# Expert rows: eight landing places for the second token tile, weighted sums shared by TensorE and VectorE, gates and routing in halves

**Profiler page.** How to read it: one execution, slowest core, us unless ns; L and a number is a source line. 1 busy time by engine, 2 the same in 40 slices (tenths; PEclk the granted TensorE clock), 3 DMA queues, 4 the chain that set the end, 5 groups by cost and what they waited for, 6 DMA issues and landing times.

```text
span 3014.1 us, 19121 instructions
## 1 busy us (share of the span) xinstructions
PE 1907.5 (63%) x6975; PEld 1221.4 (41%) x6975; DVE 2071.7 (69%) x2009; ACT 753.0 (25%) x887; POOL 933.0 (31%) x522
## 2 busy tenths in 40 slices
PE   6989999979878797899999979768700000000000
PEld 5877887767764345344444345654300000000000
DVE  5868888866769537333333344883599999999998
ACT  4767777746551103000000012220000000000000
POOL 0000000000000215011111111761148288888886
PEclk9999999989989899999999989569855555555555
DMA  6978999977378899999999997989979899999999
GB/s 247 350 271 321 396 360 362 363 260 277 138 279 304 356 421 370 422 421 422 422 421 422 412 375 282 361 315 393 357 292 415 294 398 422 422 401 422 422 419 376
DMA packets 160873, 1083.93 MB, mean 360 GB/s; under 512 B 17403, under 2 KB 25627, under 8 KB 32268
## 3 DMA queue, kind: packets, MB, share of 16 engines
q1 hardware_dynamic: 86844, 545.55, 46.5%
q0 software_dynamic: 73936, 537.17, 44.4%
HBM read 1080.51 MB, written 2.15 MB: 359 GB/s over the span
## 4 chain that ended last, share of the span: by engine, by line
PE 29%; DMA 25%; POOL 20%; DVE 15%; issue 6%; ACT 4%; SPq 0%; DVEq 0%; POOLq 0%; ACTq 0%
POOL row L1950 20%; DMA ring<-in_weights_dram 17%; PE ps L537 15%; PE ps L523 6%; DMA kv_mem<-in_weights_dram 5%; DVE resid L1502 3%; DVE w_lo L1350 3%; PE ps L528 3%; ACT w_hi L970 2%; DVE row L1476 2%; DMA work<-in_weights_dram 2%; PE ps L502 1%; DVE work L1408 1%; DMA row<-in_peer_u_dram,expert 1%; PE ps L805 1%
## 5 line engine op out<-in xcount | busy, mean ns | idle before, releaser
L1950 POOL DMA_INDIRECT row<-in_peer_u_dram,expert x256 | 411.8, 1609 | 1670.6 <-PE ps L537 903.6
L1476 DVE CUSTOM_DVE_ANT_0 row<-row,xn 128x2048 f32<-128x2048 f32 x256 | 585.1, 2290 | 475.3 <-PE ps L537 438.9
L1502 DVE SCALAR_TENSOR_TENSOR resid<-row,route,resid 128x2048 f32<-128x2048 f32 x256 | 601.7, 2350 | 100.4 <-PE ps L537 74.4
L1950 POOL DMA_INDIRECT row<-in_peer_v_dram,expert x256 | 517.4, 2021 | 347.8 <-DVE resid L1502 240.1
L1350 DVE TENSOR_TENSOR w_lo<-ring,w_hi 128x2048 fp32r<-128x2048 f32 (+2 forms) x196 | 436.2, 2228 | 119.6 <-ACT w_hi L970 80.4
L537 PE MATMUL ps<-ring,act 128*128 128x512 f32 (+1 forms) x1008 | 451.6, 599 | 30.7 <-DMA ring<-in_weights_dram 29.3
L970 ACT ACTIVATE w_hi<-ring 128x2048 fp32r<-128x2048 f32 (+2 forms) x196 | 366.1, 1868 | 191.9 <-DMA ring<-in_weights_dram 134.1
L537 PEld LDWEIGHTS ps<-ring,act 128*128 128x128 f32 x1008 | 191.1, 195 | 267.5 <-issue 209.8
L523 PE MATMUL ps<-w_hi,act_hi 128*128 128x512 f32 (+1 forms) x752 | 213.9, 407 | 17.5 <-ACT w_hi L970 12.4
L528 PE MATMUL ps<-w_lo,act_hi 128*128 128x512 f32 (+1 forms) x752 | 206.1, 396 | 2.3 <-DVE w_lo L1350 2.1
L523 PE MATMUL ps<-w_hi,act_lo 128*128 128x512 f32 (+1 forms) x752 | 205.4, 395 | 0.0
(11 more groups left out here) (202 smaller groups left out, 1923.6 us busy)
## 6 DMA issues: line engine op xcount, KB each, us to landing
ring<-in_weights_dram SPq DMA_DIRECT2D x326, 1024.0 KB, 7.4
resid<-in_weights_dram SPq DMA_DIRECT2D x56, 1024.0 KB, 7.0
kv_mem<-in_weights_dram SPq DMA_DIRECT2D x56, 1024.0 KB, 22.0
work<-in_weights_dram SPq DMA_DIRECT2D x30, 1024.0 KB, 20.4
hid<-in_weights_dram SPq DMA_DIRECT2D x12, 1024.0 KB, 9.8
ring<-in_weights_dram SPq DMA_DIRECT2D x14, 816.0 KB, 9.1
row<-in_peer_u_dram,expert POOLq DMA_INDIRECT x256, 9.0
kv_mem<-bias_rows SPq DMA_DIRECT2D x4, 1024.0 KB, 14.3
```

The source lines that it names most:

```text
L1476: e.tensor_tensor_reduce(out=rows[s][:, :], in0=rows[s][:, :], in1=xn[:, :], scale=1.0, scalar=0.0, op0=ALU.mult, op1=ALU.add, accum_out=h ...
L1502: e.scalar_tensor_tensor(resid[:, t, :], rows[s][:, :], route[:, t, j:j + 1], resid[:, t, :], ALU.mult, ALU.add).then_inc(*added_row.tick( ...
L1950: e.indirect_dma_start(rows[s][:, :], None, tables[which], bass.IndirectOffsetOnAxis(ap=expert[:, t, j:j + 1], axis=0)).then_inc(row_in[s] ...
```

**Old kernel.**

| | before |
|---|---|
| median of three runs | 3010.92 us |
| profiled execution, its own time | 3015.9 us |
| span of the profile | 3014.1 us |
| PE (TensorE matmul) busy | 1907.5 us (63%) |
| DVE (VectorE) busy | 2071.7 us (69%) |
| ACT (ScalarE) busy | 753.0 us (25%) |
| POOL (GpSimd) busy | 933.0 us (31%) |
| DMA moved | 1083.93 MB, mean 360 GB/s |

**Reference program.**

```python
def peer(xn, wq, subkeys, u, v):          # 8 heads, 128 x 128 experts, 16 chosen per head
    q = (xt @ wq).reshape(T, PEER_HEADS, 2, PEER_QDIM // 2)
    s1 = jnp.einsum('thd,nd->thn', q[:, :, 0], subkeys[0])
    s2 = jnp.einsum('thd,nd->thn', q[:, :, 1], subkeys[1])
    v1, i1 = lax.top_k(s1, PEER_TOPK)
    v2, i2 = lax.top_k(s2, PEER_TOPK)
    cand = (v1[..., :, None] + v2[..., None, :]).reshape(T, PEER_HEADS, PEER_TOPK * PEER_TOPK)
    sc, ci = lax.top_k(cand, PEER_TOPK)
    e1 = jnp.take_along_axis(i1, ci // PEER_TOPK, axis=-1)
    e2 = jnp.take_along_axis(i2, ci % PEER_TOPK, axis=-1)
    idx = e1 * PEER_NKEYS + e2
    gate = jax.nn.softmax(sc, axis=-1)
    h = jax.nn.gelu(jnp.einsum('cd,chkd->chk', xc, u[ic]))     # per chunk of 128 tokens
    return jnp.einsum('chk,chkd->cd', gc * h, v[ic])
# block: h = h + peer(rmsnorm(h, ffn_norm), ...); output: rmsnorm(h, final_norm)
```

**Modification.** Three places of the weights' ring become buffers of the gathers of tile 1 once the last weight unit is used, so that tile 1 has eight. ScalarE writes diagonal matrices with a slot's gates, and TensorE multiplies them with the v rows into four PSUM banks: 16 slots of tile 0 and 90 of tile 1 are summed there; `add_banks` adds the banks to the residual on VectorE. In tile 1 the order is 72 dots, then a sum and a dot by turns, then the other sums. Exponential, GELU and gates are made for 64 slots at a time. The table gives one more slot to each MLP panel and four more to each of the two `wo` panels of tile 1 (24 in all). Of the routing of tile 0 the second half moves into the qkv panels of tile 1, whose extra landing place is opened later in turn; of the routing of tile 1, 24 steps of the first half move into the last weight panel. Tile 0's final norm runs among the slots of tile 1.

```diff
+        rows += [ring[:, i, :] for i in range(RING)]
...
-                         ROUTE_LANDING: (first[1, ("qkv", 2)], first[1, ("kv",)]),
+                         ROUTE_LANDING: (first[1, ("wo", 0)], first[1, ("kv",)]),
...
-                slot_steps[name, u] = (u % 2) if name != ("qkv", 0) or u > 2 else 0
+                if name[0] in ("in", "out"):
+                    slot_steps[name, u] = int(u % 2 or u == 4)
+                elif name[0] == "wo":
+                    slot_steps[name, u] = 1
+                else:
+                    slot_steps[name, u] = (u % 2) if name != ("qkv", 0) or u > 2 else 0
...
+        AHEAD = HS + 8
+        PE_TILES = [[j for j in range(96, SLOTS) if j % 2], [j for j in range(SLOTS - 4) if j < SLOTS - AHEAD or j % 2]]
+        diag = [act32[:, k, :] for k in range(DK)]
+        PE_BANKS = [(0, 1, 2, 3), (4, 5, 6, 7)]
...
+        slot_order = [[(0, j) for j in range(SLOTS)] + [(1, j) for j in range(SLOTS)], [(0, j) for j in range(AHEAD)]]
+        for j in range(SLOTS):
+            slot_order[1] += [(1, j), (0, AHEAD + j)] if AHEAD + j < SLOTS else [(1, j)]
+        row_order = [(t, which, j) for t in range(TT) for which, j in slot_order[t]]
...
+        for n in range(len(row_order)):
+            s = min(range(NROWS if n >= 2 * SLOTS else NSPLIT + NLOW), key=lambda i: (-1 if row_last[i] is None else row_last[i]))
+            row_slot.append(s)
+            row_before.append(row_last[s])
+            row_turn.append(row_slot.count(s))
+            row_last[s] = n
...
+            for t in range(TT):
+                for j in PE_TILES[t]:
+                    row = row_tile(t, 1, j)
+                    q.wait_ge(*diag_made.at((t, j)))
+                    q.wait_ge(*row_landed(t, 1, j))
+                    for b, bank in enumerate(PE_BANKS[t]):
+                        if j == PE_TILES[t][0]:
+                            wait_free(bank)
+                        mm = e.matmul(ps[bank][:, :], diag[diag_no(t, j) % DK], row[:, b * BANK:(b + 1) * BANK],
+                                      start=j == PE_TILES[t][0], stop=j == PE_TILES[t][-1], **nochk)
+                    mm.then_inc(*pe_added.tick((t, j)))
...
+            def slot_weights(t, half):
+
+                cols = slice(half * HS, (half + 1) * HS)
+                q.wait_ge(*dotted.at((t, (half + 1) * HS - 1)))
+                q.wait_ge(*route_cut.at((t, half)))
+                e.activation(route[:, t, cols], route[:, t, cols], ACT.Exp).then_inc(*route_exp.tick((t, half)))
+                e.activation(hidden[:, t, cols], hidden[:, t, cols], ACT.Gelu_apprx_tanh).then_inc(
+                    *gelu_made.tick((t, half)))
...
+            def diagonals(t, tiles):
+
+                q.wait_ge(*used(1, ("wq", 1)))
+                for j in tiles:
+                    k = diag_no(t, j)
+                    if k >= DK:
+                        before = k - DK
+                        first_tiles = len(PE_TILES[0])
+                        q.wait_ge(*pe_added.at((0, PE_TILES[0][before]) if before < first_tiles
+                                               else (1, PE_TILES[1][before - first_tiles])))
+                    q.wait_ge(*gated.at((t, j // HS)))
+                    e.activation(diag[k % DK], ident, ACT.Copy, scale=route[:, t, j:j + 1]).then_inc(
+                        *diag_made.tick((t, j)))
...
-            slot_weights(1)
-            for t in range(TT):
-                q.wait_ge(*added_row.at((t, SLOTS - 1)))
-                e.activation(out_rows[t], resid[:, t, :], ACT.Square, accum_out=ms[:, t:t + 1]).then_inc(
-                    *out_squared.tick(t))
-                q.wait_ge(*out_squared.at(t))
-                e.activation(rs[:, t:t + 1], ms[:, t:t + 1], ACT.Sqrt, scale=1.0 / D, bias=eps_col).then_inc(
-                    *rooted.tick(("out", t)))
+            diagonals(0, PE_TILES[0])
+            slot_weights(1, 0)
+            out_square(0)
+            diagonals(1, [j for j in PE_TILES[1] if j < HS - 8])
+            slot_weights(1, 1)
+            diagonals(1, [j for j in PE_TILES[1] if j >= HS - 8])
+            out_square(1)
...
+            def slot_dot(t, j):
+                row = row_tile(t, 0, j)
+                q.wait_ge(*row_landed(t, 0, j))
+                e.tensor_tensor_reduce(out=row[:, :], in0=row[:, :], in1=xn[:, :], scale=1.0, scalar=0.0, op0=ALU.mult,
+                                       op1=ALU.add, accum_out=hidden[:, t, j:j + 1]).then_inc(*dotted.tick((t, j)))
...
+                e.tensor_tensor(route[:, t, cols], route[:, t, cols], hidden[:, t, cols], ALU.mult).then_inc(
+                    *gated.tick((t, half)))
...
+            def slot_sum(t, j):
+                row = row_tile(t, 1, j)
+                q.wait_ge(*row_landed(t, 1, j))
+                q.wait_ge(*gated.at((t, j // HS)))
+                if added[t]:
+                    q.wait_ge(*added_row.at(added[t]))
+                e.scalar_tensor_tensor(resid[:, t, :], row[:, :], route[:, t, j:j + 1], resid[:, t, :],
+                                       ALU.mult, ALU.add).then_inc(*added_row.tick((t, j)))
+                added[t] = t, j
+
+            def add_banks(t):
+
+                q.wait_ge(*pe_added.at((t, PE_TILES[t][-1])))
+                q.wait_ge(*added_row.at(added[t]))
+                for b, bank in enumerate(PE_BANKS[t]):
+                    at = resid[:, t, b * BANK:(b + 1) * BANK]
+                    e.tensor_tensor(at, ps[bank][:, :], at, ALU.add).then_inc(*added_row.tick(("banks", t, b)))
+                added[t] = "banks", t, 3
...
             def slots(t):
-                yield from slot_dots(t)
-                slot_gates(t)
-                yield from slot_sums(t)
-
-            first_routing, first_slots = routing(0), slots(0)
-
-            def route_steps(n):
+
+                for which, j in slot_order[t]:
+                    if which == 0:
+                        slot_dot(t, j)
+                        yield 0, j
+                        if j == HS + 7:
+                            slot_gates(t, 0)
+                    elif j not in PE_TILES[t]:
+                        slot_sum(t, j)
+                        yield 1, j
+                    if (which, j) == (1, HS - 4 if t else 6):
+                        slot_gates(t, 1)
+
+            first_slots = slots(0)
+            first_routing, last_routing = ([route_half(t, half) for half in range(2)] for t in range(TT))
...
-                        route_steps(80 if u == 0 else 12)
+                        if u == 0:
+                            route_steps(0, SLOTS)
...
+                        if t:
+                            route_steps(1, 3)
...
+                    if t and u >= 4:
+                        for _ in range(6):
+                            next(last_routing[0], None)
...
+            for which, j in slots(1):
+                for _ in range(4):
+                    next(last_routing[1], None)
+                if (which, j) == (0, 24):
+                    add_banks(0)
+                if (which, j) == (0, 96):
+                    final(0)
+                if (which, j) == (1, SLOTS - 4):
+                    add_banks(1)
+            final(1)
...
-            for n in range(2 * TT * SLOTS):
-                t, which, j = n // (2 * SLOTS), n // SLOTS % 2, n % SLOTS
-                s, before = n % NROWS, n - NROWS
+            for n, (t, which, j) in enumerate(row_order):
+                s, before = row_slot[n], row_before[n]
                 q.wait_ge(*chosen.at((t, j // HS)))
-                if before < 0:
-                    q.wait_ge(*unit_used.at(T1 - 1))
-                elif before // SLOTS % 2 == 0:
-                    q.wait_ge(*dotted.at((before // (2 * SLOTS), before % SLOTS)))
+                if before is None:
+                    q.wait_ge(*(unit_used.at(T1 - 1) if s < NSPLIT + NLOW else used(1, ("wq", 1))))
                 else:
-                    q.wait_ge(*added_row.at((before // (2 * SLOTS), before % SLOTS)))
+                    bt, bwhich, bj = row_order[before]
+                    read = dotted if bwhich == 0 else pe_added if bj in PE_TILES[bt] else added_row
+                    q.wait_ge(*read.at((bt, bj)))
                 e.indirect_dma_start(rows[s][:, :], None, tables[which], bass.IndirectOffsetOnAxis(
                     ap=expert[:, t, j:j + 1], axis=0)).then_inc(row_in[s], 16)
```

More of the change, by code:

```diff
@@ L404, in build @@
         chosen, route_cut, route_exp = signal("chosen"), signal("route_cut"), signal("route_exp")
+        gated, diag_made, pe_added = signal("gated"), signal("diag_made"), signal("pe_added")
         dotted, gelu_made, added_row = signal("dotted"), signal("gelu_made"), signal("added_row")
@@ L482, in build, with diag_no, row_tile, row_landed @@
         made = np.cumsum(list(slot_steps.values()))
-        ALL_DOTTED = list(slot_steps)[int(np.argmax(made >= SLOTS))]
+        DOTTED_AT = [list(slot_steps)[int(np.argmax(made >= (half + 1) * HS))] for half in range(2)]
```

(66 more changed lines are left out.)

**After the run.** Run time went down by 0.81%.

The changed kernel takes 2987.95 us (median of four runs, 2984.85 to 2995.61) beside 3013.53 us for the kernel before (now the median of four): a ratio of 0.9919, 95% interval 0.9899 to 0.9938, or about 25 us less. The profiled execution took 2984.85 us, with a span of 2983.1 us. The last weight unit is now used at about 2213 us instead of 2160, so 770 us of tail (what lies behind the last weight unit) are left instead of 854: the 24 slots moved forward are 59.8 us of gathers at 2.49 us each, and some 25 us of the tail are gone. The spans of the two traces differ by 31 us; the other 6 us lie ahead of the last weight unit.

What follows compares the result with a forecast made beforehand. DMA bounds the kernel at 422 GB/s; VectorE limits the tail only where tile 1's routing lies between slots, losing 52 us. Gain 52 - 5 - 18 - 5 - 5 = 19 us gives 2992 us, range 2964 to 3025.

Steps and rivals of the forecast that it cites:

- Moving 24 slots into the MLP is no gain by itself: Second tile's MLP, DMA full at 422 GB/s: 24 slots moved there lengthen that stage by what they take off the tail.
- its 22 us in the first routing half: Tail, first half of tile 1's routing: early steps and TensorE's every second sum win all but about 5 of 27 us.
- 24 routing steps leave the tail: First half of tile 1's routing: moving 24 steps out of the tail helps leave only about 5 of 27 us.
- 5 of 27 us would stay: First half of tile 1's routing, in the tail: about 5 us of its 27 us loss remain after the change.
- Three more buffers hide 7.5 us of the second routing half: Second half of tile 1's routing, between dots: three buffers hide 3 x 2.49 = 7.5 of 25 us; some 18 stay.
- The other sums on TensorE win nothing: Sums on TensorE outside the first routing half: relieve an engine already just under the DMA there, and win nothing.
- Bank sums 5 us: Bank sums among the dots and at the end of the kernel: add about 5 us.
- smaller ring 5 us: During the qkv panels: the smaller ring adds about 5 us.
- The way to slower: Tail: TensorE's clock stays at 0.50, a row costs about 7.2 us, total about 3180 us; chance of slower 0.15.
- 458 us for 90 rows: Tail: 90 rows take 458 us, or 648 us if TensorE's clock stayed at 0.50.

**Why the prediction was right, and which steps of it were not.**

The forecast was 2992 us, 19 us less than before, and 2988 us was measured, about 25 us less. The limit was named rightly. In the tail, which is what lies behind the last weight unit, DMA at 422 GB/s decides, at 2.49 us a gather. Only where the routing of tile 1 lies between the slots does VectorE hold the gathers back, once for each half of the routing. What follows is told in lost time: the length of a stretch times (1 - its GB/s / 422). "Turns" are the stretches in which TensorE takes every second row and VectorE the others.

That the sum came near is in part luck. The whole tail lost 72 us before and 48 after, 25 us less, as the trace splits them: 19 us in the first routing half (forecast 22), 6.5 in the second (7.5), 4 where the gates used to be made in one piece (not in the forecast) and 2 in smaller places, less 7 us at the end (forecast 5 for bank sums). Another 5 us were forecast for a smaller ring and did not show clearly. And the largest term was counted without its condition.

**The main cause.** TensorE's turns now lie beside the first routing half. In the 90 us behind the last weight unit the loss fell from 31 to 12 us, and that is 19 of the tail's 25 us. With all sums put back on VectorE 15 of the 19 are lost again; which of the other moves gives the remaining 4 stays open. One sum and four routing steps take VectorE 3.6 to 4.1 us there, and two gathers 4.98 us, so where TensorE takes every second row VectorE has room for the steps. Five kernels show it, by their medians and by one trace each:

| slots early in the weight stages | who sums | time | lost in those 90 us | lost in the tail |
|---|---|---|---|---|
| 24 more | turns from slot 97 (the change) | 2987.95 us | 12 us | 48 us |
| 24 more | VectorE alone | 3003.05 us | 27 us | 63 us |
| as before | turns from slot 97 | 3013.64 us | 27 us | 70 us |
| as before | VectorE alone | 3008.15 us | 28 us | 63 us |
| as before | turns from slot 69 | 2983.40 us | 7 us | 45 us |

With the 24 slots early the turns win 15 us of the tail. With the slots as before, turns from slot 97 cost it 7 us: they begin with TensorE at 0.50 of its clock and five buffers, and DMA falls to 373 GB/s in their first 30 us. Turns from slot 69 win 18.

**"Moving 24 slots into the MLP is no gain by itself": the step that failed.** As an account of DMA it holds: the MLP and the undisturbed tail both run at 422 GB/s, and without turns the tail loses 63 us with either slot table. But the prediction then counted the turns (its 22 us in the first routing half) as a term of their own, and they are none. With the slot table of before put back, and nothing else, the kernel took 3013.64 us, 26 us more, because 61 slots were left at the last weight unit instead of 37. The routing half was over before slot 97, and TensorE's turns began only behind it, where VectorE had nothing to give away. The prediction should have asked which slots lie under the routing.

**"24 routing steps leave the tail": no gain.** With the steps put back the kernel took 2983.87 us (ratio to before 0.9895, 0.9860 to 0.9930, beside 0.9919 for the change). The turns hide them. The estimate that 5 of 27 us would stay was off at both ends. The 27 us left out the first 15 us behind the last weight unit and the last 10 us of the half, which lost 31 us. And 12 us stayed, most of it in the first 30 us (269 GB/s), where the slots ahead of 97 are still VectorE's alone.

**"Three more buffers hide 7.5 us of the second routing half": right in size, but only half of their worth.** That half lost 27 us before and 20.5 us after, and with five buffers 27 us again. Not foreseen was that the turns need them: with five buffers DMA ran at 393, 413, 417 and 418 GB/s where eight give 422, another 11 us, and the kernel took 3016.69 us. A row stays in its buffer for TensorE's 3.67 us instead of VectorE's 2.35 us, and longer where the clock is low: with five buffers the first three rows, begun at a clock of 0.50, took 13.17 us, and two rows behind a wait of 2.81 us took 8.80 us at 0.83.

**"The other sums on TensorE win nothing": right.** With all sums on VectorE the stretch without routing ran at 421 to 422 GB/s too; VectorE at 2.29 to 2.35 us a row was already below the 2.49 us of a gather.

**Gates in halves: no term in the forecast.** Before, VectorE did no row for 3.8 us between the last dot of tile 1 and its first sum, and DMA lost 4 us around that; after, the same work lies between dots and sums and nothing is lost. With only five buffers, too, the 30 us in which the first half's exponential and GELU are made ran at 422 GB/s, so it isn't the eight buffers that hide it. The halves weren't undone alone.

**Bank sums 5 us, smaller ring 5 us.** The end did cost: the last 33 us lost 15 us (8 us before), with 2.49 us of bank sums and 1.28 us of a table load in the last chain. Some 2.5 us of the 7 us more are no cost: before, the outputs of both tiles were stored at the very end, which counts as DMA work there; now tile 0's goes out at 2637 us. From the end of the last gather to the end of the kernel it is 17 us instead of 13, so the cost is some 4 us. But the kernel without bank sums lost 15 us there as well, so the price isn't the bank sums', and which part of the new end has it stays open. The smaller ring isn't settled: the 180 us from 950 us on lost 13 us before and 11 us in the trace of the change, but 12 to 17 us in the six other kernels, which run the same code there. So it costs between nothing and about 5 us. The routing of tile 0 was spread out in the same stretch, and the two weren't tried apart.

**The way to slower, TensorE at 0.50 of its clock, did not happen with eight buffers.** It stood at 0.50 (1.2 GHz) while idle. When the turns of tile 1 began at 2510.8 us, after 200 us of idling, it was granted 0.78 in the first 10 us and 1.00 (2.4 GHz) in the next, with DMA at 421 and 422 GB/s all the while. In the long stretch it was 0.98 to 1.00, although each turn leaves TensorE idle for 1.29 us. A row took 3.67 us, near the 3.6 us read from the MLP, against 4.98 us of two gathers. The Trainium skill, "TensorE: Matmul & The Clock Gate", section "What's actually happening", has the clock follow how busy the engine has lately been. The trace agrees, with 0.50 while TensorE idled and 0.98 to 1.00 in the turns. (The forecast's 458 us for 90 rows are the 184 gathers of that stretch at 2.49 us; 90 pairs would be 448 us. Nothing hangs on it.)

**What to carry to other kernels.**

When a stretch is bound by one engine because two kinds of work fall together there, look up which items of the stream lie under it before you price a relief: work handed to another engine counts only for those items, and a schedule change that looks neutral can move them in or out. Changes that share a stretch are one term; test them crossed, each alone and both together. And when a consumer holds a buffer longer than the one it replaces, count the buffers again.

**What was not expected of the hardware.**

Four float32 matmuls of 128x512 a row, with 1.29 us of idling in each 4.98 us, kept TensorE at a granted clock of 0.98 to 1.00. Where it waited longer for a row, with five buffers, a cut of 10 us around the wait shows less: 0.83 with a wait of 2.81 us, 0.66 with one of 4.52 us. And with DMA saturated by gathers, it made no difference to the rate whether GpSimd issued them evenly (2.19 us each and 0.30 us between, in the kernel before with five buffers) or in pairs with waits of 2.20 us between the pairs (the changed kernel with eight): 422 GB/s either way. In pairs with five buffers it was 393 to 418 GB/s.
